# Value and gate groups of an attention block as one pair with two Strassen blocks

**Profiler page.** How to read it: one execution, slowest core, us unless ns; L and a number is a source line. 1 busy time by engine, 2 the same in 40 slices (tenths; PEclk the granted TensorE clock), 3 DMA queues, 4 the chain that set the end, 5 groups by cost and what they waited for, 6 DMA issues and landing times.

```text
span 1746.8 us, 20385 instructions
## 1 busy us (share of the span) xinstructions
PE 1734.1 (99%) x7905; PEld 1439.1 (82%) x7905; DVE 1326.7 (76%) x1457; ACT 987.0 (57%) x1228; POOL 28.8 (2%) x54
## 2 busy tenths in 40 slices
PE   9999999999999999999999999999999999999998
PEld 7888888888888888888888888888888888888886
DVE  7577687887575757678765579888888788888886
ACT  6767678554555555555465465555555545555554
POOL 1100000000000000000000000000000000000000
PEclk9999999999999999999999999999999999999999
DMA  9565665666565655556755456566666565566663
GB/s 337 176 203 163 213 183 167 204 206 196 160 210 168 217 169 189 172 166 216 269 189 185 144 169 191 192 196 194 194 202 218 186 210 198 181 195 196 213 201 109
DMA packets 176048, 338.23 MB, mean 194 GB/s; under 512 B 10704, under 2 KB 15312, under 8 KB 175696
## 3 DMA queue, kind: packets, MB, share of 16 engines
q1 hardware_dynamic: 173376, 327.98, 58.8%
q0 software_dynamic: 1296, 5.24, 0.9%
q10 hardware_dynamic: 1280, 3.71, 0.5%
HBM read 334.80 MB, written 2.10 MB: 193 GB/s over the span
## 4 chain that ended last, share of the span: by engine, by line
PE 97%; DVE 2%; ACT 0%; issue 0%; DMA 0%; ACTq 0%; DVEq 0%; POOLq 0%; POOL 0%
PE group L486 28%; PE group L488 28%; PE group L487 28%; PE side L486 3%; PE side L487 2%; PE side L488 2%; PE side L549 2%; DVE w_lo L1253 1%; PE side L683 0%; PE side L667 0%; DVE x_res L1603 0%; DMA x_T_in<-in_x_T 0%; DVE x_res L1748 0%; ACT w_hi L858 0%; PE side L621 0%
## 5 line engine op out<-in xcount | busy, mean ns | idle before, releaser
L858 ACT ACTIVATE w_hi<-w_raw 128x1024 fp32r<-128x1024 f32 x612 | 619.2, 1024 | 490.6 <-PE group L488 477.1
L1253 DVE TENSOR_TENSOR w_lo<-w_raw,w_hi 128x1024 fp32r<-128x1024 f32 x612 | 707.6, 1179 | 237.0 <-ACT w_hi L858 231.6
L486 PE MATMUL group<-w_hi,x_hi 128*128 128x512 f32 x1460 | 573.1, 393 | 0.8 <-DVE w_lo L1321 0.6
L488 PE MATMUL group<-w_hi,x_lo 128*128 128x512 f32 x1460 | 568.5, 389 | 0.0
L487 PE MATMUL group<-w_lo,x_hi 128*128 128x512 f32 x1460 | 568.4, 389 | 0.0
L486 PEld LDWEIGHTS group<-w_hi,x_hi 128*128 128x128 f32 x1460 | 274.1, 188 | 59.3 <-DVE w_lo L1253 2.3
L488 PEld LDWEIGHTS group<-w_hi,x_lo 128*128 128x128 f32 x1460 | 274.0, 188 | 57.5
L487 PEld LDWEIGHTS group<-w_lo,x_hi 128*128 128x128 f32 x1460 | 274.2, 188 | 55.2
L858 ACT ACTIVATE w_hi<-w_sums 128x1024 fp32r<-128x1024 f32 x98 | 104.0, 1061 | 178.8 <-PE group L488 151.6
L1253 DVE TENSOR_TENSOR w_lo<-w_sums,w_hi 128x1024 fp32r<-128x1024 f32 x98 | 119.8, 1224 | 93.6 <-ACT w_hi L858 93.6
L486 PE MATMUL group<-w_hi,inner_hi 128*128 128x512 f32 x274 | 106.9, 390 | 0.2 <-DVE x_res L1603 0.2
(11 more groups left out here) (329 smaller groups left out, 1791.8 us busy)
## 6 DMA issues: line engine op xcount, KB each, us to landing
w_raw<-in_w_in SPq DMA_DIRECT2D x223, 512.0 KB, 4.3
w_raw<-in_w_ffn_gate SPq DMA_DIRECT2D x88, 512.0 KB, 4.1
w_raw<-in_w_ffn_up SPq DMA_DIRECT2D x88, 512.0 KB, 4.6
w_raw<-in_w_ffn_down SPq DMA_DIRECT2D x88, 512.0 KB, 4.8
w_raw<-in_w_rnn_proj SPq DMA_DIRECT2D x32, 512.0 KB, 4.7
w_raw<-in_w_attn_proj SPq DMA_DIRECT2D x32, 512.0 KB, 4.4
w_raw<-in_w_mix_out SPq DMA_DIRECT2D x32, 512.0 KB, 4.4
w_raw<-in_w_xkv SPq DMA_DIRECT2D x16, 512.0 KB, 3.7
```

What stands on the lines that cost most here:

```text
L486: nc.tensor.matmul(out, h, whi[:, s, k, :], start=start, stop=False)
L488: return nc.tensor.matmul(out, l, whi[:, s, k, :], start=False, stop=stop)
L858: nc.scalar.activation(whi[:, s, ks], src[:, ks], ACT.Copy).then_inc(hi_ready[s], 1)
L1253: V_.tensor_tensor(wlo[:, s, ks], src[:, ks], whi[:, s, ks].bitcast(F32), ALU.subtract).then_inc(w_ready[s], 1)
```

**Timings so far.**

| | before |
|---|---|
| median of 3 runs | 1748.58 us (1748.45 to 1749.13) |
| profiled execution, its own time | 1749.07 us |
| its span | 1746.8 us |
| TensorE matmul busy (PE) | 1734.1 us, 99% |
| weight load busy (PEld) | 1439.1 us, 82% |
| VectorE busy (DVE) | 1326.7 us, 76% |
| ScalarE busy (ACT) | 987.0 us, 57% |
| granted TensorE clock | 0.999 |

**Reference program.**

```python
def hybrid_mixer(h, ...):                      # h = rmsnorm(x), 256 tokens x 2048
    proj = h @ w_in                            # columns: xr | yr | q | k | v | g_rnn | g_attn, 2048 each
    ...
    q, k = partial_rope(q), partial_rope(k)    # 16 heads of 128
    o = moba_attention(q, k, v)                # 256 tokens: causal softmax attention
    attn_out = o @ w_attn_proj
    merged = jax.nn.sigmoid(g_rnn) * rnn_out + jax.nn.sigmoid(g_attn) * attn_out
    return merged @ w_mix_out
```

**Change tried.** The value and gate groups of every block become one pair with the plan O0 O1 O2 O6 W3 O4 W5 O7, 20 steps in all; the key pair's plan gets one plain step more ahead of its first Strassen block. The two halves of the new pair are folded and joined by VectorE straight into the tiles of the values and of the gate, and scaled there by ScalarE. What a block does with its probabilities from the transposes on moves into the first steps of the pair that follows, which is the next key pair or, behind the last block, the first pair of the attention output. The exponentials stand in steps 8 and 9 of the new pair, the scaling of the probabilities in step 12.

```diff
-KEY_PLAN = "O0 O1 W3 O2 O4 W5 O6 O7".split()
+KEY_PLAN = "O0 O1 O2 W3 O4 W5 O6 O7".split()
+VALUE_PLAN = "O0 O1 O2 O6 W3 O4 W5 O7".split()
...
+    elif _stage == "v":
+        PLACED.append(((_stage, _j), ("g_attn", _j), VALUE_PLAN))
+    elif _stage == "g_attn":
...
+        def fold_of(first, half):
+
+            if first[0] == "v":
+                return sig_attn[:, :, first[1] * GW:(first[1] + 1) * GW] if half else vtok[:, :, :]
+            return {"k": kq_fold, "attn_out": attn_fold}.get(first[0], fold)[:, half]
...
-                in_group("v", j)
-                in_group("g_attn", j)
+                pair(("v", j), (w_in,) * 2, 0, [IN_COLS[name] + j * GW for name in ("v", "g_attn")])
...
+            def attention_end(c, j):
+
+                if c == 1:
+                    pe.wait_ge(sem("folded"), folds)
+                    pe.wait_ge(sem("prob"), j + 1)
+                    pt1 = side[1][:, 0:2, :].rearrange("p a (b k) -> p (a b) k", b=2)
+                    for b in range(NB):
+                        nc.tensor.transpose(side[0][:, b, 0:P], prob[:, b, 0:P], ident)
+                        nc.tensor.transpose(side[0][:, b, P:2 * P], prob[:, b, P:2 * P], ident)
+                        last = nc.tensor.transpose(pt1[:, b, :], prob[:, b, 2 * P:3 * P], ident)
+                    last.then_inc(sem("prob_T_ps"), 1)
+                if c == 3:
+                    pe.wait_ge(sem("prob_T"), j + 1)
+                    pe.wait_ge(sem("v_scaled"), j + 1)
+                    for b in range(NB):
+                        v0, v1 = vtok[:, 0, b * P:(b + 1) * P], vtok[:, 1, b * P:(b + 1) * P]
+                        nc.tensor.matmul(side[0][:, b, :], v0, probT[:, b, 0:2 * P], start=True, stop=False)
+                        last = nc.tensor.matmul(side[0][:, b, P:2 * P], v1, probT[:, b, 2 * P:3 * P], start=False, stop=True)
+                    last.then_inc(sem("attn_o"), 1)
...
+                        attention_end(c, j - 1)
                         if kind == "A" and kp == FIRST_SUM[first]:
-                            pe.wait_ge(sem("sums_lo"), 2)
                             pe.wait_ge(sem("folded"), folds)
...
-                for c in gemm_of("v", j, xhi, xlo):
+                first = ("v", j)
+                for c, kind, kp in pair_of(first, xhi, xlo, ks_hi, xs_lo, K_SUMS):
                     if c == 2:
                         pe.wait_ge(sem("k_rot"), j + 1)
+                        if folds > KG // 2:
+                            pe.wait_ge(sem("folded"), folds)
...
-                for c in gemm_of("g_attn", j, xhi, xlo):
-                    if c == 5:
-                        pe.wait_ge(sem("prob"), j + 1)
...
-                        pe.wait_ge(sem("prob_T"), j + 1)
-                        wait_taken(pe, GI["v", j])
...
+                    if kind == "A" and kp == FIRST_SUM[first]:
+                        pe.wait_ge(sem("sums_lo"), 2)
+                        pe.wait_ge(sem("masked"), j + 1)
+                folds += 1
...
-                    if q == 0 and c == 0:
-                        pe.wait_ge(sem("attn_lo"), KG - 1)
+                    if q == 0:
+                        attention_end(c, KG - 1)
                     if q > 0 and c in (2, 3):
                         merge_T(q - 2 + c - 2)
                     if kind == "A" and kp == FIRST_SUM[first]:
                         pe.wait_ge(sem("sums_lo"), 3)
-                        pe.wait_ge(sem("folded"), folds)
+                        if q > 0:
+                            pe.wait_ge(sem("folded"), folds)
+                            pe.wait_ge(sem("merged_lo"), q)
+                    if q == 0 and kind == "D" and kp == FIRST_SUM[first]:
...
+            def attention_end(c, j):
+
+                if c == 0:
+                    wait_taken(act, GI["v", j])
+                    for tt in range(TT):
+                        last = nc.scalar.activation(vtok[:, tt, :], vtok[:, tt, :], ACT.Copy, scale=rstd["x"][:, tt:tt + 1])
+                    last.then_inc(sem("v_scaled"), 1)
+                if c == 1:
+                    act.wait_ge(sem("prob_T_ps"), j + 1)
+                    nc.scalar.activation(probT[:, :, 0:2 * P], side[0][:, :, :], ACT.Copy)
+                    nc.scalar.activation(probT[:, :, 2 * P:3 * P], side[1][:, 0:2, :].rearrange("p a (b k) -> p (a b) k", b=2),
+                                         ACT.Copy).then_inc(sem("prob_T"), 1)
+                if c == 2:
+                    wait_taken(act, GI["g_attn", j])
+                    cols = slice(j * GW, (j + 1) * GW)
+                    for tt in range(TT):
+                        nc.scalar.activation(sig_attn[:, tt, cols], sig_attn[:, tt, cols], ACT.Tanh, scale=hrstd["x"][:, tt:tt + 1])
+                if c == 3:
+                    act.wait_ge(sem("attn_o"), j + 1)
+                    nc.scalar.activation(vhi[:, j * NB:(j + 1) * NB, :], side[0][:, :, :], ACT.Copy).then_inc(sem("attn_hi"), 1)
...
+                    if c in (8, 9):
                         act.wait_ge(sem("neg_max"), j + 1)
-                        for b in range(2 * c, 2 * c + 2):
+                        for b in range(2 * (c - 8), 2 * (c - 8) + 2):
...
-                    if c == 2:
-                        evac_in("v", j, toks(vtok), rstd["x"], ACT.Copy)
...
-                    if c == CG - 1:
-                        evac_in("g_attn", j, [sig_attn[:, tt, j * GW:(j + 1) * GW] for tt in range(TT)], hrstd["x"], ACT.Tanh)
...
+                if at_ is not None and c == min(at_ + 2, len(STEPS[first]) - 2):
+                    V_.tensor_tensor(fold[1][:, 1, :], Q5, fold[0][:, 1, :], ALU.subtract)
+                    then(V_.tensor_tensor(fold[1][:, 0, :], Q5, fold[1][:, 0, :], ALU.subtract))
...
+            def attention_end(c, j):
+
+                if c == 4:
+                    dve.wait_ge(sem("attn_hi"), j + 1)
+                    V_.tensor_tensor(vlo[:, j * NB:(j + 1) * NB, :], side[0][:, :, :], vhi[:, j * NB:(j + 1) * NB, :].bitcast(F32), ALU.subtract)\
+                        .then_inc(sem("attn_lo"), 1)
...
+                        attention_end(c, j - 1)
...
-                for c in splits(N0["v", j], CG):
+                first = ("v", j)
+                count = len(STEPS[first])
+                for c in splits(N0[first], count):
+                    fold_rest(first, c)
...
+                            .then_inc(sem("masked"), 1)
...
+                    if c == 12:
...
+                    if c >= count - 2:
+                        half = c - (count - 2)
+                        join(first, half, END[("v", "g_attn")[half], j])
```

More of the change, by code:

```diff
@@ L103 @@
     elif _stage == "q" and _j > 0:
+        continue
+    elif _stage == "v":
+        PLACED.append(((_stage, _j), ("g_attn", _j), VALUE_PLAN))
+    elif _stage == "g_attn":
         continue
@@ L302, in slot_of @@
             return n % R, n // R
-        def fold_of(first):
-            return {"k": kq_fold, "attn_out": attn_fold}.get(first[0], fold)
+        def fold_of(first, half):
+            if first[0] == "v":
+                return sig_attn[:, :, first[1] * GW:(first[1] + 1) * GW] if half else vtok[:, :, :]
+            return {"k": kq_fold, "attn_out": attn_fold}.get(first[0], fold)[:, half]
         def raw_of(n):
@@ L703, in _ @@
                         pe.wait_ge(sem("sums_lo"), 3)
-                        pe.wait_ge(sem("folded"), folds)
+                        if q > 0:
+                            pe.wait_ge(sem("folded"), folds)
+                            pe.wait_ge(sem("merged_lo"), q)
+                    if q == 0 and kind == "D" and kp == FIRST_SUM[first]:
                         pe.wait_ge(sem("attn_lo"), KG)
-                        if q > 0:
-                            pe.wait_ge(sem("merged_lo"), q)
                 folds += 1
@@ L895, in first_fold @@
                     wait_product(act, N0[first] + c)
-                    nc.scalar.activation(fold_of(first)[:, 0, 0, :], P1, ACT.Copy).then_inc(sem("fold_copied"), 1)
+                    nc.scalar.activation(fold_of(first, 0)[:, 0, :], P1, ACT.Copy).then_inc(sem("fold_copied"), 1)
             squared = [0]
@@ L1070, in _ @@
                             scaled(ktok, "k", j)
-                for c in splits(N0["v", j], CG):
+                first = ("v", j)
+                for c in splits(N0[first], len(STEPS[first])):
+                    first_fold(first, c)
                     if c == 0:
@@ L1082, in _ @@
                         mem_squares(2 * (j - 1) + 1)
-                for c in splits(N0["g_attn", j], CG):
-                    if c in (0, 1):
+                    if c in (8, 9):
                         act.wait_ge(sem("neg_max"), j + 1)
-                        for b in range(2 * c, 2 * c + 2):
+                        for b in range(2 * (c - 8), 2 * (c - 8) + 2):
                             for tt, cols in ((0, slice(0, P)), (1, slice(P, 3 * P))):
@@ L1089, in _ @@
```

(26 more changed lines are left out.)

**After the run.** The kernel now needs 1.0% more time.

| | before | after |
|---|---|---|
| median | 1748.51 us (1748.35 to 1749.13) | 1767.2 us (1766.77 to 1767.58) |
| ratio, 95% interval | | 1.0105 [1.0093, 1.0117] |
| span of the profiled execution | 1746.8 us | 1764.8 us |
| matmul busy (PE) | 1734.1 us, x7905 | 1735.0 us, x7881 |
| weight load busy (PEld) | 1439.1 us | 1434.1 us |

The account below looks back on a forecast made before the run. TensorE was taken to bound the attention blocks. Each of four pairs takes 5.9 us of waits and gives 1.4 back, 18 us more; with some overlap possible, 1765 us was predicted, range 1752 to 1772.

Parts of the forecast that it names:

- The products: Four value and gate pairs on TensorE: 6 products of 512 columns fewer in each, 24 x 0.226 = 5.4 us less.
- Exponentials between the weight copies on ScalarE: ScalarE, value and gate pair: exponentials stand between weight copies, making step 12 late by about 1 us.
- the second copy: ScalarE's weight copy behind the exponentials' second half: about 1 us; step 13's low part starts 7.3 us after the first block's start.
- 5.9 us of waits against 1.4: Each value and gate pair: 5.9 us of TensorE waits, 1.4 given back; 4 x 4.5 = 18 us more.
- The serial sum: VectorE's operations from step 13's low part to the join, added without overlap, ending 26.3 us after the first block's start.
- the allowance of 1.6 us for overlap: Four value and gate pairs: some of the 18 us may be overlapped better than summed; forecast 1765 us.
- The join waits: End of each pair: the following pair writes the same buffer and must wait for the join that frees it.
- The other side: VectorE runs ahead, nothing waits, only the 24 products count: 1743.2 us; faster by over 0.2% had chance 0.10.

**Why the prediction was right.**

The change was forecast to be slower, 1765 us with a range of 1752 to 1772; it took 1767.2 against 1748.5.

The main cause: TensorE waits for ScalarE and VectorE four times in each of the four value and gate pairs, 5.9 us in all (6.7 in the first pair), and gets back 1.4 us of products. ScalarE and VectorE deliver weights in program order, at most four steps ahead of TensorE. A Strassen block has four steps, A to D, and they take only 4.75 us; it wants sums of weight tiles too, and the exponentials, the scaling of the probabilities, the folds of the block's sums and the join (which frees the PSUM buffer of the values) stand in that same order. The sum closes: 24.5 us of waits, less about 1.1 that the loads behind them catch up (0.07 each), less 5.4 for the products, is 18.0 us; the spans of the two profiled executions are 18.0 apart as well. What each part was worth, from runs with parts taken out or placed elsewhere (each set against the kernel before in its own series):

| version | us | against before |
|---|---|---|
| the change | 1767.2 | +18.7 |
| the pair and all moves, no Strassen block in it | 1749.08 | +0.3 |
| the change without the exponentials | 1752.16 | +3.4 |
| without exponentials and scaling | 1748.92 | +0.1 |
| all work kept, exponentials and scaling elsewhere | 1754.21 | +5.4 |
| besides, four plain steps behind the second block instead of two, the row maxima later, and the last block's scaling earlier | 1747.94 | -1.0 |

Point by point:

- *The products: 24 of them, 5.4 us less.* Right: the page has 7881 matmuls instead of 7905, and the pace of the weight loads stayed at 0.226 us.
- *Exponentials between the weight copies on ScalarE make step 12, the first plain step behind the first Strassen block, late by about 1 us.* Right in kind; that wait was 1.4 us. Taking the exponentials out was worth 15.0 us of the 18.7, since they also start the backlog that later becomes the waits before step A (1.2 us) and step C (1.8 us) of the second block. The scaling of the probabilities was worth another 3.2.
- *From the second copy on, VectorE works without a pause up to the join, which ends 26.3 us behind the start of the first block, where TensorE wants it at 20.4.* Right: the load that waits for the join stands 26.1 us behind the block's first load (567.56 and 541.46), and VectorE shows no gap over 0.2 us from 549.05 to 567.50. Two small errors partly cancel in it: that stretch began 7.6 us behind the block's first load instead of 7.3, and lasted 18.5 us instead of 19.0. The prediction named two of the waits, before step 12 and at the join, and the total; the trace spreads the total over four.
- *5.9 us of waits against 1.4, 18 us for four pairs, and then 1765 because some might overlap better.* The serial sum gives 1766.6; the allowance of 1.6 us for overlap was wrong in size: three pairs came out 0.2 us below the sum for each, and the first 0.6 above it. That one waited 2.25 instead of 1.45 us before step 12, since a table load of 1.28 us stands ahead of its exponentials, of which about 0.8 us lies on the path.
- *The join waits because only one plain pair of steps stands behind the second block.* Right, and it matters apart from the backlog: with exponentials and scaling out, VectorE was ahead before the last steps (it waited 0.79 us for ScalarE), and the join was still late by 1.4 us, because four low parts, four folds and the join take it 8.6 us where TensorE needs 6.8. In the version with four plain steps behind the block that wait was gone in three pairs of four.
- *The other side: nothing waits, 1743.2 us.* No version reached it. The best arrangement tried of all the work, at 1747.94 us with an interval that holds no change, still had about 4 us of waits. No run left out the weight sums or the folds alone, so what they cost apart from the rest is not shown.

ScalarE's table load in the first pair, from the timeline after:

```profile
442.78 1.06 ACT L876 ACTIVATE w_hi<-w_sums 128x1024 fp32r<-128x1024 f32 x1 [1.66 <-PE group L494]
443.86 1.28 ACT L1129 ACT_TABLE_LOAD   x1
445.16 0.40 ACT L1129 ACTIVATE prob<-prob,nmax 128x128 f32<-128x128 f32 x1
```

From the start of that copy to the first exponential pass 2.38 us, in the second pair 1.56 (541.94 to 543.50). The Trainium skill, "ScalarE: Activation LUTs", section What ACT_TABLE_LOAD costs, gives about 1.28 us for the load itself, which the trace shows, and 2.66 us for a switch together with a drain. By that figure more would have been lost; here the copy ended at 443.84 and the exponential began at 445.16, 1.32 us in all.

**What to carry to other kernels.**

A saving on the engine that bounds the kernel is kept only if the engines that feed it can deliver earlier too: add up, in program order, what stands between two deliveries on each feeding engine, and set it against the shorter time. Shares of busy time don't show this (VectorE was busy for 78% of the span after the change, and for 79% in the version that was 19 us faster); the timeline of a like stretch before the change did, to within 0.3 us in three pairs and 0.6 in the first. When steps get shorter in one place, try the side work where steps are long: here that alone took 13 us off with all work kept. And leave enough steps between the last block and the next group for the operations that free the buffer: here they take 8.6 us, and step D with the two plain steps behind it gave 6.8.

**What was not expected of the hardware.**

With ScalarE, VectorE and TensorE all loaded, the durations stayed what they were: the low part of a weight tile took 1.22 us alone and about 1.16 us in a run of four (4.62 us) in the change, and 1.22 us before it. No slowing by contention shows in these traces, which is why a serial sum of rows held. After each wait the second weight load came 0.11 us behind the first instead of 0.23 (547.62 and 547.73), and the loads made up a little of the wait: the 35 intervals from 557.88 to 565.74 took 7.86 us, where 0.2265 us each, the pace of the first block, makes 7.93. So each wait cost about 0.07 us less than it shows.

One wait cost more than it shows. With the exponentials and the scaling placed elsewhere, TensorE stood idle for 2.9 us before the transposes behind the last attention block. The granted clock was 1.00 up to 755 us, 0.50 (1.2 GHz) from 755.5 to 758 and 1.00 (2.4 GHz) from 758.5 on; the transposes' weight loads started 0.21 us apart instead of 0.11, and 1.3 us went beyond the wait. Behind the longest wait of the change, 2.25 us in its first pair, the granted clock stayed at 1.00 and the loads kept their pace.
